# Low-rank products of the time mixing on opposite row halves, and the chunk-end decay read from a transpose

## The diff under test

The padded weights of the two low-rank products (one 128-row operand each, with the other 64 rows zero) become one array of 128 rows that holds w2 in the upper and a2 in the lower 64. Each product is then done with 64x64 tiles: the decay's on row half 0, the other on row half 1, alternating. The decay's result goes to the PREP bank, the other to the free upper halves of the two state banks, so both are issued together, at the place of the first. VectorE reads both one after the other, ahead of the z factor and of level 4. The chunk-end decay is no longer summed by a product with a column mask and then exponentiated: the exponentiated cumulative decay is transposed and its last column of each chunk is copied. The zeroing of the padded weights and its waits go.

```diff
@@ -428,7 +428,7 @@
         first = sb("first", [P, 2, P])
         par = sb("par", [P, 7, GW])
         W0, A0, KK, KA, RK, GG, GB = range(7)
-        w2a2 = sb("w2a2", [P, 2, AW])
+        w2a2 = sb("w2a2", [P, AW])
         lora = sb("lora", [P, P])
         wa = sb("wa", [P, 2 * AW])
         ld, iclr = wa[:, 0:AW], wa[:, AW:]
@@ -456,7 +456,7 @@
         bank = [psum[:, i, :] for i in range(8)]
         PREP, S_BANK, U_BANK, R_BANK = 2, 3, 5, 6
         s = Sems(nc, ctx, "em",
-                 "cst mu zero half loaded0 loaded1 loaded2 first first_out raw state_in lora_T lora w_mm w_in a_mm2 a_in tanh ld kk sqk ss rs kp "
+                 "cst mu half loaded0 loaded1 loaded2 first first_out raw state_in lora_T lora wa_mm w_in a_in tanh ld kk sqk ss rs kp "
                  "cum cprev exps pprev pend_mm pend z_nat b_nat k_nat r_nat rk bonus z_T b_T k_T r_T z_out b_out k_out r_out a_mm "
                  "zb_in masked eye_in x1 y_mm ym tx_mm tx_new zk_mm rhs_mm rhs u_mm u s_mm s_new out_mm y_out "
                  "centred ysq var rstd ynorm gated stored0 stored1 pool dve", kept)
@@ -496,6 +496,7 @@
 
             return 2 * (LEVELS * t + lv) + g + 1
 
+        a_product = psum[:, S_BANK:S_BANK + 2, GW:]
         turn_bank = {"b": PREP, "z": S_BANK, "k": S_BANK + 1, "r": U_BANK}
         STEPS = NT + 2
 
@@ -545,13 +546,12 @@
                                dram[e_rows[e], :].rearrange("p (q h v) -> p q h v", q=2, h=2)[:, :, h, :])
 
             load(0)
-            sp.wait_ge(s["zero"], 1)
             for i, a in enumerate((w0, a0, k_k, k_a, r_k, gn_g, gn_b)):
                 for e in range(2):
                     sp.dma_start(par[e_rows[e], i, :], row(a[GW * e:GW * (e + 1)]).broadcast_to([HD, GW])).then_inc(s["cst"], 16)
             sp.dma_start(cst[:], consts).then_inc(s["cst"], 16)
-            sp.dma_start(w2a2[0:HD, 0, :], w2).then_inc(s["cst"], 16)
-            sp.dma_start(w2a2[HD:P, 1, :], a2).then_inc(s["cst"], 16)
+            sp.dma_start(w2a2[0:HD, :], w2).then_inc(s["cst"], 16)
+            sp.dma_start(w2a2[HD:P, :], a2).then_inc(s["cst"], 16)
             load(1)
             load(2)
             for j, a in enumerate((row(mu), state_shift)):
@@ -581,10 +581,8 @@
         def _(pool):
             g = nc.gpsimd
             do = Seq(pool, s["pool"])
-            g.memset(w2a2[:].rearrange("p a b -> p (a b)"), 0.0).then_inc(s["zero"], 1)
             g.memset(half[:], -0.5).then_inc(s["half"], 1)
             pool.wait_ge(s["half"], 1)
-            pool.wait_ge(s["zero"], 1)
 
             def shift(t):
 
@@ -677,12 +675,12 @@
                 v.tensor_tensor(by_chunk(kk[:]), k_of(t), param(KK), ALU.mult).then_inc(s["kk"], 1)
 
             def prep_w(t):
-                dve.wait_ge(s["w_mm"], t + 1)
+                dve.wait_ge(s["wa_mm"], t + 1)
                 v.tensor_tensor(by_chunk(ld), by_chunk(bank[PREP]), param(W0), ALU.add).then_inc(s["w_in"], 1)
 
             def prep_a(t):
-                dve.wait_ge(s["a_mm2"], t + 1)
-                v.tensor_tensor(by_chunk(iclr), by_chunk(bank[PREP]), param(A0), ALU.add).then_inc(s["a_in"], 1)
+                dve.wait_ge(s["wa_mm"], t + 1)
+                v.tensor_tensor(by_chunk(iclr), a_product, param(A0), ALU.add).then_inc(s["a_in"], 1)
 
             def prep_ld(t):
 
@@ -814,7 +812,7 @@
             for t in range(STEPS):
                 run([(masks, t, 0), (level, t, 1), (masks, t, 1), (norm_a, t - 2), (prep_cprev, t + 1), (level, t, 2),
                      (prep_kn, t + 1), (state, t - 1, 0), (prep_kp, t + 1), (level, t, 3), (prep_b, t + 1), (norm_b, t - 2),
-                     (prep_w, t + 2), (prep_z, t + 1), (level, t, 4), (prep_a, t + 2), (prep_kk, t + 2), (state, t - 1, 1),
+                     (prep_w, t + 2), (prep_a, t + 2), (prep_z, t + 1), (level, t, 4), (prep_kk, t + 2), (state, t - 1, 1),
                      (level, t, 5), (norm_c, t - 2), (turned, t + 1, 0), (turned, t + 1, 1), (prep_ld, t + 2), (prep_bonus, t + 1),
                      (mask_zb, t + 1, 0), (blocks_of_two, t + 1, 0), (mask_zb, t + 1, 1), (blocks_of_two, t + 1, 1),
                      (prep_ss, t + 2)])
@@ -849,7 +847,8 @@
 
             def prep_pend(t):
                 act.wait_ge(s["pend_mm"], t + 1)
-                a.activation(pend[:, t % PEND_RING, :], bank[PREP][:, 0:UNITS], ACT.Exp).then_inc(s["pend"], 1)
+                last = (DT if t == NPT else CHUNK) - 1
+                a.copy(pend[:, t % PEND_RING, :], bank[PREP][:, last::CHUNK]).then_inc(s["pend"], 1)
 
             def turned(t, j):
 
@@ -916,7 +915,6 @@
         def _(pe):
             mm, tr = nc.tensor.matmul, nc.tensor.transpose
             pe.wait_ge(s["cst"], 16 * CSTS)
-            pe.wait_ge(s["zero"], 1)
 
             def prep_lora_T(t):
                 pe.wait_ge(*shifted(t))
@@ -924,20 +922,19 @@
                     pe.wait_ge(s["pend"], t)
                 tr(bank[PREP][:, 0:P], low[:, t % LORA_RING, :], ident[:]).then_inc(s["lora_T"], 1)
 
-            def lora_mm(which):
+            def prep_wa(t):
+
+                pe.wait_ge(s["lora"], t + 1)
+                if t >= 2:
+                    pe.wait_ge(s["masked"], 4 * (t - 1))
+                if t >= 3:
+                    pe.wait_ge(s["s_new"], index[t - 3, 0] + 2)
                 for c in range(NCH):
                     for e, r_ in enumerate(e_rows):
-                        m = mm(bank[PREP][r_, GW * c:GW * (c + 1)], lora[:, CHUNK * c:CHUNK * (c + 1)],
-                               w2a2[:, which, GW * e:GW * (e + 1)], start=True, stop=True)
-                return m
-
-            def prep_w(t):
-                pe.wait_ge(s["lora"], t + 1)
-                lora_mm(0).then_inc(s["w_mm"], 1)
-
-            def prep_a(t):
-                pe.wait_ge(s["w_in"], t + 1)
-                lora_mm(1).then_inc(s["a_mm2"], 1)
+                        for which, k_ in enumerate(e_rows):
+                            out = bank[PREP][r_, GW * c:GW * (c + 1)] if which == 0 else bank[S_BANK + c][r_, GW:]
+                            m = mm(out, lora[k_, CHUNK * c:CHUNK * (c + 1)], w2a2[k_, GW * e:GW * (e + 1)], start=True, stop=True)
+                m.then_inc(s["wa_mm"], 1)
 
             def prep_cum(t):
                 pe.wait_ge(s["a_in"], t + 1)
@@ -951,9 +948,8 @@
 
                 pe.wait_ge(s["exps"], t + 1)
                 pe.wait_ge(s["cprev"], t + 1)
-                n = 2 if t == NPT else 0
                 for l in range(PAIRS):
-                    m = mm(bank[PREP][:, 2 * l:2 * l + 2], ld[:, P * l:P * (l + 1)], c_ends[:, n:n + 2], start=True, stop=True)
+                    m = tr(bank[PREP][:, P * l:P * (l + 1)], pc[:, P * l:P * (l + 1)], ident[:])
                 m.then_inc(s["pend_mm"], 1)
 
             def turn(t, name):
@@ -966,7 +962,9 @@
                         pe.wait_ge(s["a_in"], t + 2)
                     else:
                         pe.wait_ge(s["pend"], t + 1)
-                elif name == "z" and t >= 2:
+                elif name in "zk" and has(t + 1):
+                    pe.wait_ge(s["a_in"], t + 2)
+                if name == "z" and t >= 2:
                     pe.wait_ge(s["s_new"], index[t - 2, 1] + 2)
                 for l in range(PAIRS):
                     m = tr(bank[turn_bank[name]][:, P * l:P * (l + 1)], src[:, P * l:P * (l + 1)], ident[:])
@@ -1061,6 +1059,8 @@
                     m.then_inc(s["u_mm"], 1)
                 elif stage == 2:
                     pe.wait_ge(s["u"], i + 1)
+                    if c and has(t + 3):
+                        pe.wait_ge(s["a_in"], t + 4)
                     for q in range(HP):
                         for e, r_ in enumerate(e_rows):
                             u = slice(HD * (HP * c + q), HD * (HP * c + q + 1))
@@ -1076,13 +1076,11 @@
                     m.then_inc(s["out_mm"], 1)
 
             prep_lora_T(0)
-            prep_w(0)
-            prep_a(0)
+            prep_wa(0)
             prep_cum(0)
             prep_pend(0)
             prep_lora_T(1)
-            prep_w(1)
-            prep_a(1)
+            prep_wa(1)
             for name in "bzkr":
                 turn(0, name)
             for g in range(2):
@@ -1090,8 +1088,8 @@
             for t in range(STEPS):
                 run([(rec, t - 1, 0, "values"), (blocks_of_two, t, 0), (blocks_of_two, t, 1), (rec, t - 1, 0, 0), (level_y, t, 1), (level_tx, t, 1),
                      (prep_cum, t + 1), (rec, t - 1, 0, 1), (level_y, t, 2), (prep_pend, t + 1), (level_tx, t, 2),
-                     (rec, t - 1, 0, 2), (prep_lora_T, t + 2), (rec, t - 1, 0, 3), (level_y, t, 3), (prep_w, t + 2), (rec, t - 1, 1, "values"), (level_tx, t, 3),
-                     (rec, t - 1, 1, 0), (level_y, t, 4), (prep_a, t + 2), (rec, t - 1, 1, 1), (level_tx, t, 4), (rec, t - 1, 1, 2),
+                     (rec, t - 1, 0, 2), (prep_lora_T, t + 2), (rec, t - 1, 0, 3), (level_y, t, 3), (prep_wa, t + 2), (rec, t - 1, 1, "values"), (level_tx, t, 3),
```

(1 more changed line is left out.)

## The program it belongs to

```python
r, k, v, wl, al = jnp.split(ps, [...], axis=-1)      # wl, al: 64 columns each
w = -jax.nn.softplus(-(w0 + jnp.tanh(wl) @ w2)) - 0.5
decay = jnp.exp(-jnp.exp(w))
a = jax.nn.sigmoid(a0 + al @ a2)
...
k = k * (1.0 + (a - 1.0) * k_a)
def step(S, inp):
    r_t, w_t, k_t, v_t, kk_t, a_t = inp
    sa = jnp.einsum('bhij,bhj->bhi', S, -kk_t)
    S = (S * w_t[:, :, None, :] + sa[..., None] * (kk_t * a_t)[:, :, None, :]
         + v_t[..., None] * k_t[:, :, None, :])
    return S, jnp.einsum('bhij,bhj->bhi', S, r_t)
s_final, ys = lax.scan(step, s0, xs)
```

## Where the time went without the edit

| what | value |
| --- | --- |
| time, median of 3 runs | 2196.17 us (2192.55 to 2200.23) |
| span of the profiled execution, slowest core (core 3) | 2204.0 us |
| spans of the other cores | 2176.6 to 2199.9 us |
| mean granted TensorE clock, core 3 | 0.919 |
| time mixing, first to last matmul of its levels | 795 to 1341 us |
| from 1000 to 1100 us: PE busy | 91.16 us, clock 1.00 |
| the same 100 us: VectorE / ScalarE / GpSimd busy | 75.90 / 40.22 / 47.39 us |
| the same 100 us: share of the DMA engines | 0.34 |

### Profiler output for the unedited kernel

The page is one execution under the profiler, slowest core; times in us unless marked ns, Lnnn a source line. Parts: engine busy times, 40 slices in busy tenths (PEclk is TensorE's granted clock), DMA queues, the critical chain, the costliest instruction groups (busy, mean ns, idle before and its releaser), DMA issues. The chain is left out here.

```text
span 2204.0 us, 49700 instructions; the slowest of 8 cores (2176.6 to 2204.0 us)
## 1 busy us (share of the span) xinstructions
PE 1838.0 (83%) x22061; PEld 1546.2 (70%) x22061; DVE 794.7 (36%) x1607; ACT 394.3 (18%) x831; POOL 729.5 (33%) x421
## 2 busy tenths in 40 slices
PE   5799999999999479899899993399958999968344
PEld 4799999999999468788788883144427777746221
DVE  4422222000000066777777773245521000025134
ACT  1100000000000034334443431112201000015110
POOL 3022222210331143454444342465623666500102
PEclk9999999999999789999999997698878999989677
DMA  7644444222221542423323201845413324244512
GB/s 190 170 143 134 148 132 125 67 90 85 92 84 44 123 88 34 75 55 59 75 49 65 44 13 45 248 157 171 123 51 137 144 107 143 97 121 141 187 40 78
DMA packets 125787, 230.04 MB, mean 104 GB/s; under 512 B 16581, under 2 KB 77348, under 8 KB 125238
## 3 DMA queue, kind: packets, MB, share of 16 engines
q1 hardware_dynamic: 107390, 159.90, 24.5%
q0 software_dynamic: 17488, 56.03, 10.1%
q10 hardware_dynamic: 696, 10.94, 1.9%
HBM read 156.49 MB, written 82.88 MB: 109 GB/s over the span
## 5 line engine op out<-in xcount | busy, mean ns | idle before, releaser
L207 PE MATMUL ei_ps<-ei_w_high,x_high 128*128 128x336 f32 (+4 forms) x1616 | 495.6, 307 | 38.7 <-DVEq L260 20.7
L207 PE MATMUL ei_ps<-ei_w_high,x_low 128*128 128x336 f32 (+4 forms) x1616 | 495.5, 307 | 0.0
L207 PE MATMUL ei_ps<-ei_w_low,x_high 128*128 128x336 f32 (+4 forms) x1616 | 495.1, 306 | 0.0
L207 PEld LDWEIGHTS ei_ps<-ei_w_high,x_high 128*128 128x128 f32 (+2 forms) x1616 | 298.0, 184 | 42.4 <-DVEq L260 20.7
L207 PEld LDWEIGHTS ei_ps<-ei_w_low,x_high 128*128 128x128 f32 (+2 forms) x1616 | 298.3, 185 | 1.8
L207 PEld LDWEIGHTS ei_ps<-ei_w_high,x_low 128*128 128x128 f32 (+2 forms) x1616 | 297.3, 184 | 1.8
L171 POOL TENSOR_TENSOR ei_w_high<-ei_w,ei_one 128x2688 fp32r<-128x2688 f32 (+1 forms) x13 | 54.2, 4166 | 522.3 <-PE ei_ps L207 509.3
L1225 PE MATMUL eo_b<-eo_w,eo_yT 128*128 128x512 f32 (+1 forms) x352 | 183.4, 688 | 8.7 <-ACT eo_yT L1340 8.7
L1225 PEld LDWEIGHTS eo_b<-eo_w,eo_yT 128*128 128x128 f32 (+1 forms) x352 | 74.3, 214 | 110.5 <-issue 108.3
L245 DVE COPY ei_stage<-ei_ps 128x256 f32<-128x256 f32 (+4 forms) x58 | 26.7, 460 | 345.6 <-PE ei_ps L207 345.6
L207 PE MATMUL oi_ps<-oi_w_high,x_high 128*128 128x512 f32 (+1 forms) x352 | 141.6, 402 | 7.9 <-POOL oi_w_low L174 7.9
(11 more groups left out here) (272 smaller groups left out, 3082.3 us busy)
## 6 DMA issues: line engine op xcount, KB each, us to landing
oi_w<-in_odd_w_in POOLq DMA_DIRECT2D x10, 2048.0 KB, 9.9
s_p<-ei_stage SPq DMA_DIRECT2D x120, 168.0 KB
eo_taps<-s_p SPq DMA_DIRECT2D x30, 512.0 KB, 9.7
em_rkv<-s_p SPq DMA_DIRECT2D x32, 384.0 KB, 5.4
em_rkv<-s_p_before POOLq DMA_DIRECT2D x32, 384.0 KB, 6.5
ei_w<-in_w_rec POOLq DMA_DIRECT2D x8, 1344.0 KB, 10.1
s_p<-oi_stage SPq DMA_DIRECT2D x42, 256.0 KB, 2.1
s_p_before<-ei_stage SPq DMA_DIRECT2D x60, 168.0 KB
```

What stands on the lines that cost most here:

```text
L207: mm = nc.tensor.matmul(ps[n % NB][0:rows, 0:cw], x[:, k, lo:lo + rows], y[:, b, k, 0:cw], start=(k == 0 and i == 0), stop=(k == KD - 1 an ...
```

## Measured

Faster: a run takes 1.1% less time than it did.

| | before | after |
| --- | --- | --- |
| time, median of 4 runs each | 2198.20 us (2192.55 to 2208.96) | 2175.98 us (2173.21 to 2179.81) |
| ratio, 95% interval | | 0.9891 [0.9858, 0.9924] |
| span of the profiled execution | 2204.0 us | 2177.9 us |
| PE busy over the span | 1838.0 us | 1807.6 us |
| tile period in the time mixing, mean of 12 | 33.25 us | 31.84 us |

The kernel became 22 us faster; 14 us had been forecast, in a range of 2171 to 2193 us. The tile period is the distance between two writes of pend on ScalarE, one a tile. The mean is taken over the last twelve; the shortest leaves out the first three, where the pipeline fills. Both are of the slowest core; the shortest is the same within 0.02 us on all eight cores (32.51 to 32.53 us before, 31.40 or 31.41 us after).

The account below looks back on a forecast made before the run. TensorE was taken to set the pace in the time mixing (busy 91 of 100 us). Decay 0.4 plus low-rank 0.4 gave 0.8 us a tile, 14 us over 17 tiles: 2182 us, range 2171 to 2193.

Parts of the forecast that it names:

- The decay term: Chunk-end decay on TensorE: four two-column products (1.05 us) become four transposes (0.66 us), taking 0.4 us a tile off the path.
- The length of the low-rank group: Low-rank products on TensorE: two groups of 1.08 us become one of about 1.0 us, so 1.1 us leaves TensorE.
- The feared case: Low-rank products on opposite row halves do not overlap: eight take over 3 us against 2.16, 2208 us; chance of slower 0.05.
- The step that failed: Ahead of level 4's products: VectorE's first mask is ready near 9.3, so they start 0.4 us sooner, not 1.1.

## Review

### Why the direction was right and the size too small

**The main cause.** The kernel became faster by 22 us (ratio 0.9891, interval 0.9858 to 0.9924) because each tile of the time mixing got shorter on TensorE's in-order queue: the tile period without hold-ups fell from 32.51 to 31.40 us, over 17 tiles. The new decay alone took 0.40 us off it (ratio 0.9966, interval 0.9939 to 0.9993), the new low-rank products alone 0.70 us (ratio 0.9906, interval 0.9866 to 0.9945); the two add up to 1.10 of 1.11 us. In the low-rank part two groups of products, followed after 1.01 and 1.02 us, became one that is followed after 0.92 us.

**The decay term was right.** It was forecast at 0.4 us a tile, from four products that span 1.05 us and become four transposes that span 0.66 us, none of it hidden. With the decay changed and nothing else, the shortest period fell by 0.40 us.

**The length of the low-rank group was nearly right.** The forecast was about 1.0 us for eight 64x64 products on all four quarters, with 1.1 us taken off TensorE. In the trace the group spans 1.09 us and the next one starts 0.92 us behind its start; the two old groups had 1.01 and 1.02 us between starts, so 1.1 us left the queue. Three groups beside them closed up by 0.06, 0.09 and 0.05 us as well, which no term of the forecast held and no run explains: 1.3 us in all, of which 0.57 us went into the new wait ahead of level 4's products and 0.75 us moved them. The feared case, that opposite row halves would not overlap at 256 columns, did not come. With padded 128-row weights, both products still in one group but one after the other, the group took 1.88 us to the next start and the tile 0.42 us more. The feared case had been priced at 0.4 us a product, over 3 us for the group, which no row bears out: the padded group, the nearest to it that was run, is shorter than the two old ones together (2.03 us). The Trainium skill, TensorEngine Tiling (Array Packing), section Tiling Modes, lists 64x64 as four independent tiles that can execute matmuls in parallel; the trace agrees, with 0.92 us against 1.88 us for eight products.

**The step that failed: what of the low-rank gain reaches the path.** The forecast let 0.4 us of 1.1 through, since VectorE would deliver level 4's first mask only at 1009.3 us on the clock of the tile that it read (the products of level 4 started there at 1009.76): the end of the z factor, VectorE's product of kk and pprev, at 1008.27, plus 0.69 for the second addition (VectorE's reading of the second low-rank product), which the change puts ahead of it, plus half a mask pass. That sum took the z factor's 1.36 us for its own length. Half of it is a wait: GpSimd was making its product kn at the time, and the z factor ends 0.54 to 0.56 us behind the end of that product, in three orders of VectorE's work. What is put ahead of it fills the wait and does not move its end. With the change it starts 0.6 us later in the tile, takes 0.77 us and ends 7.61 us behind the transpose of the low columns, the TensorE instruction that begins the low-rank work of a tile, against 7.59 us before. Three runs show it. With the z factor ahead of the second addition it took 1.36 us, TensorE waited 0.97 us and not 0.38, and the period was 32.00 us. With GpSimd's two products kn and rn cut to a few columns, in the same order, it took 0.67 us and the period was 31.31 us. With the second addition moved behind the masks it took 1.36 us and the period was 31.40 us, as with the change. So the 0.69 us that the forecast charged for the second addition were not due. The low-rank part was worth 0.70 us a tile and not 0.4.

**Why the z factor waited.** The z factor ends at the same distance behind kn's product whether it starts 0.47 or 1.07 us into it (1.36 or 0.77 us long), so it stands still until kn is through. The product of kk, which slid under GpSimd's product rn, grew from 0.68 to 1.09 us. GpSimd waits too: rn took 1.71 to 1.75 us where it began under the z factor, and 1.27 or 1.28 us in the three tiles, with the z factor between the two additions, in which it began first. The Trainium skill, SBUF — State Buffer, section Who interferes with whom, says that a VectorE instruction with two inputs in SBUF contends with a GpSimd instruction that reads SBUF, and that the order of issue decides which of them blocks. The trace agrees for products of 512 columns, with the lengths just given. The two additions and the masks, which read one input from PSUM, kept their length under the same GpSimd products (0.67 us for the second addition, 0.74 us for the two masks). The waiting did not go away: VectorE has 0.59 us less of it ahead of level 4's masks and 0.41 us more behind them, where it has slack.

**A second slip, the other way.** The forecast read the start of level 4's products in a tile in which 30 records of TensorE's took 1.36 us; in a tile without a hold-up the same 30 took 1.04 us. In that one the products started 8.75 us behind the transpose of the low columns and not 9.07. From such a tile the same reasoning would have given 0.1 us and not 0.4 for the low-rank part (z factor's end at 7.59, plus 0.69, plus 0.37: first mask at 8.65 us). The change brought them to 8.00 us: 0.75 us. The two slips partly cancelled: a reading of the undisturbed tile would have forecast 0.5 us a tile, about 9 us in all, against the 22 us measured. That 14 us came as near as it did is in part luck.

**What stays open.** 1.11 us over 17 tiles are 19 us, while the mean period fell by 1.41 us on the slowest core, 21 us over fifteen. The rest lies in tiles with hold-ups, which were fewer in the profiled execution of the changed kernel. Over its eight cores the mean period is 0.54 us above the shortest, against 0.88 us before; the variants lie between 0.64 us (the low-rank products alone) and 0.85 us (the decay alone). That is one execution each, and single cores overlap (0.42 to 0.93 us with the change, 0.62 to 1.35 us before). What the hold-ups are is open, and whether the change makes them rarer or the new wait swallows them, was not tried.

### What to carry to other kernels

An instruction's recorded length can hold a wait. Before moving work ahead of a VectorE operation, compare its length with others of its size, and look at what GpSimd does beside it: if it ends a fixed time behind a GpSimd product, work put ahead of it was free here, up to the 0.6 us of the wait. Where a queue is in order, read the path in the shortest tile period, as an average or a single tile can hold a stall. When a shortened group leaves a wait behind, as 0.38 us here, the next engine is the limit, and more taken off TensorE ahead of it only lengthens the wait. Where groups of matmuls overlap, measure such a wait by the distance between starts (1.03 us against 0.46 us here), since its printed length of 0.38 us is counted from a modelled end.

### What the runs showed of the hardware

- A VectorE operation on 128x512 float32 with both inputs in SBUF took 0.67 us alone and 1.36 us when it began 0.47 us into a GpSimd product of the same size. Where it began inside such a product, it ended 0.54 to 0.56 us behind it in every tile read.
- A GpSimd product of that size took 1.71 to 1.75 us when it began under that VectorE operation, and 1.27 or 1.28 us when it began ahead of it.
- A GpSimd power on 128x8, with a recorded 2.21 us, did not slow the VectorE operation.
- Sixteen records of 64x64 products with 256 columns, over all four quarters of the array, were followed by the next group after 0.92 us; the same arithmetic with padded 128-row weights after 1.88 us.
- A float32 transpose of 128x128 has one record per call, and four were followed after 0.58 us. Four float32 products with 128x128 weights and only two columns have two records each and were followed after 0.98 us.
